# First-layer expert biases put into PSUM by ScalarE instead of by an opening matmul

## The edit

The matmul `bias` and its operands `b1_hl`, `b1_raw` and `pick` are gone. SyncE loads the item's bias row, broadcast to all 128 partitions, in two halves of 128x1024 floats (512 KB each) from DRAM. ScalarE writes each block's 128x512 biases into the block's bank ahead of its products (`seed`), adding 1 for the linear blocks, and all products of the block add to what is there. One matmul on each of banks 0 and 1 (`opened`) stands ahead of the first item.

```diff
-        b1_hl = rounded("b1_hl", "big1", 0, 2 * DFF)[:, :]
+        b1_s = big[1][:, 0:2 * DFF]
...
+        def seeds(i, b):
+
+            return seeded, i * 4 + (b + 1)
...
             sp.wait_ge(*full("ya7"))
-            for half in range(2):
-                sp.dma_start(b1_raw[half * E:(half + 1) * E, :], b1).then_inc(b1_in, 16)
...
                 if i == 1:
-                    sp.wait_ge(b1_ready, 1)
+                    for h in range(2):
+                        sp.dma_start(b1_s[:, h * DFF:(h + 1) * DFF], b1[0, h * DFF:(h + 1) * DFF].partition_broadcast(P))\
+                            .then_inc(b1_in[h], 16)
...
+            def bias_load(e, h):
+
+                sp.dma_start(b1_s[:, h * DFF:(h + 1) * DFF],
+                             b1[bass.ds(e, 1), h * DFF:(h + 1) * DFF].rearrange("o n -> (o n)").partition_broadcast(P))\
+                    .then_inc(b1_in[h], 16)
+
             def item(i):
                 now, after = expert(i), expert(i + 1)
                 for c in range(HI_AHEAD, EC):
                     load(after if BODY[c][0] else now, i, c)
+                    if c == 4:
+                        sp.wait_ge(seeded, i * 4)
+                        bias_load(now, 1)
+                    if c == 9:
+                        sp.wait_ge(*seeds(i, 1))
+                        bias_load(after, 0)
...
-            act.wait_ge(b1_in, 32)
-            linear = b1_raw[0:2 * E, :].rearrange("p (a t n) -> p a t n", a=2, t=2)[:, :, 1, :]
-            act.activation(linear, linear, ACT.Identity, bias=ones[0:2 * E, 0:1]).then_inc(b1_one, 1)
-            act.wait_ge(b1_one, 1)
-            act.wait_ge(b1_zero, 1)
-            act.activation(b1_hl, b1_raw, ACT.Copy).then_inc(b1_rounded, 1)
...
+            def seed(i, b, first=False):
+
+                if not first:
+                    act.wait_ge(l_ready if b % 2 else u_ready, i * 2 + b // 2)
+                act.wait_ge(b1_in[b // 2], i * 16 + 16)
+                src, dst = b1_s[:, b * NC5:(b + 1) * NC5], bank[b % 2][:, :]
+                if b % 2:
+                    act.activation(dst, src, ACT.Identity, bias=ones[:, 0:1]).then_inc(seeded, 1)
+                else:
+                    act.activation(dst, src, ACT.Copy).then_inc(seeded, 1)
...
                 for c in range(EC):
                     act.wait_ge(w_used, i * EC + (FIRST + c))
+                    if c in (0, 3):
+                        seed(i, 3 if c else 2)
...
+                    if c == 5:
+                        seed(i + 1, 0)
...
+                    if c == 9:
+                        seed(i + 1, 1)
...
-            dve.memset(b1_raw[2 * E:P, :], 0.0).then_inc(b1_zero, 1)
             merged_rows(1)
-            dve.wait_ge(b1_rounded, 1)
-            TT(b1_hl[E:2 * E, :], b1_raw[E:2 * E, :], b1_hl[E:2 * E, :].bitcast(F32), ALU.subtract)\
-                .then_inc(b1_ready, 1)
...
-            def pick_bias(i):
-
-                e = dve.value_load(item_e[0:1, bass.ds(i, 1)], min_val=0, max_val=E - 1)
-                dve.tensor_copy(pick, con("pick")[:, bass.ds(e, 1)].to_broadcast([P, P])).then_inc(pick_ready, 1)
...
-            def bias(b, block):
-                MM(bank[b][:, :], pick, b1_hl[:, block * NC5:(block + 1) * NC5], start=True, stop=False)
...
                     if c == L0:
-                        bias(1, 1)
+                        pe.wait_ge(*seeds(i, 1))
                     if c == G1:
-                        pe.wait_ge(u_ready, i * 2 + 1)
-                        bias(0, 2)
+                        pe.wait_ge(*seeds(i, 2))
                     if c == L1:
                         transpose_acts(i, 0)
-                        bias(1, 3)
+                        pe.wait_ge(*seeds(i, 3))
...
                         transpose_acts(i, 1)
-                        pe.wait_ge(pick_ready, i + 2)
-                        pe.wait_ge(u_ready, i * 2 + 2)
-                        bias(0, 0)
+                        pe.wait_ge(*seeds(i + 1, 0))
```

More of the change, by code:

```diff
@@ L78 @@
 _at = 0
-for _n, _w in (("ident", P), ("before", P), ("ones", P), ("expert_id", E), ("item_id", N_ITEMS + 1), ("pick", E),
+for _n, _w in (("ident", P), ("before", P), ("ones", P), ("expert_id", E), ("item_id", N_ITEMS + 1),
                ("row", 1), ("slot_id", P), ("id_hi", NT * TOPK), ("id_lo", NT * TOPK),
@@ L273, in build @@
         xe, ye = big[1][:, 3 * D:4 * D + E], big[1][:, 2 * D:3 * D]
-        b1_hl = rounded("b1_hl", "big1", 0, 2 * DFF)[:, :]
+        b1_s = big[1][:, 0:2 * DFF]
         x_hi, x_lo = (rounded(f"x_{n}", "big2", i * D, KD, P) for i, n in enumerate(("hi", "lo")))
-        b1_raw = ring[:, 11, :]
         w_hi = [rounded(f"w_hi{i}", f"big{3 + i // 2}", (i % 2) * CH, CH)[:, :] for i in range(N_HI)]
@@ L279, in build @@
         a_hi, a_lo = (rounded(f"a_{n}", "big2", (2 + i) * D, FT, P) for i, n in enumerate(("hi", "lo")))
-        pick = rounded("pick", "big0", CH + 3 * NC5, P)[:, :]
         flat_u = uT.rearrange("p c t -> p (c t)")
@@ L370, in build @@
         index_seen = sem("index_seen")
-        b1_zero, b1_in, b1_ready = sem("b1_zero"), sem("b1_in"), sem("b1_ready")
-        b1_one, b1_rounded = sem("b1_one"), sem("b1_rounded")
-        pick_ready = sem("pick_ready")
+        b1_in = [sem(f"b1_in{h}") for h in range(2)]
+        opened, seeded = sem("opened"), sem("seeded")
         w_rounded, w_split, w_used = sem("w_rounded"), sem("w_split"), sem("w_used")
@@ L525, in _ @@
                     .then_inc(landed[slot], 16)
+            sp.wait_ge(*seeds(0, 1))
+            bias_load(second, 0)
             for c in (D1, D1 + 1):
@@ L950, in _ @@
             round_first(2)
+            def seed(i, b, first=False):
[7 more added lines that the diff above has]
+                    act.activation(dst, src, ACT.Copy).then_inc(seeded, 1)
+            act.wait_ge(opened, 1)
+            seed(0, 0, True)
+            seed(0, 1, True)
             def round_rows(i, h):
@@ L1352, in _ @@
                 dve.wait_ge(sum_out[i], 16)
-            dve.tensor_copy(pick, con("pick")[:, 0:1].to_broadcast([P, P])).then_inc(pick_ready, 1)
             split_rows(0, 0)
@@ L1398, in item @@
                         combine(i, 1, L1 + 1)
-                        pick_bias(i + 1)
             split_first(2)
@@ L1708, in transpose_acts, with products, MM @@
                 last.then_inc(a_full, 1)
-            def bias(b, block):
-                MM(bank[b][:, :], pick, b1_hl[:, block * NC5:(block + 1) * NC5], start=True, stop=False)
-            def products(dst, hi, lo, k0, s, i, first, final):
+            def products(dst, hi, lo, k0, s, i, first, final, onto_seed=False):
+                def MM(*a, **k):
+                    return pe.matmul(*a, skip_group_check=onto_seed, **k)
                 w_l = w_lo[ring_slot(s)].rearrange("p (k n) -> p k n", k=KQ)
@@ L1726, in gate_up @@
             def gate_up(b, half, s, i):
-                products(bank[b][:, :], x_hi, x_lo, KQ * half, s, i, False, half == 1)
+                products(bank[b][:, :], x_hi, x_lo, KQ * half, s, i, False, half == 1, True)
             def down(d, half, s, i):
@@ L1764, in item @@
                         down(half, 1, s, i)
+            pe.wait_ge(*emptied("lg2"))
+            pe.wait_ge(*emptied("xt6"))
+            for b in range(2):
+                last = MM(bank[b][:, :], ident, cst_s[:, 0:NC5], start=True, stop=True)
+            last.then_inc(opened, 1)
             pe.wait_ge(first_ready, 1)
@@ L1776, in _ @@
             TR(b[0:1, 2 * NI:3 * NI], item_c, ident[0:NI, 0:NI]).then_inc(bank_full, 1)
-            pe.wait_ge(b1_ready, 1)
-            pe.wait_ge(pick_ready, 1)
-            bias(0, 0)
+            pe.wait_ge(*seeds(0, 0))
             for half in range(2):
@@ L1819, in _constants @@
         "item_id": np.broadcast_to(np.arange(N_ITEMS + 1), (P, N_ITEMS + 1)),
-        "pick": (i[:, None] % E == np.arange(E)) & (i[:, None] < 2 * E),
         "row": i[:, None], "slot_id": np.broadcast_to(SLOT_0 + i, (P, P)),
```

## The computation

```python
def clamped_swiglu(gu):
    x_glu = jnp.minimum(gu[..., ::2], SWIGLU_LIMIT)
    x_lin = jnp.clip(gu[..., 1::2], -SWIGLU_LIMIT, SWIGLU_LIMIT)
    return x_glu * jax.nn.sigmoid(SWIGLU_ALPHA * x_glu) * (x_lin + 1.0)
...
    def expert_block(args):
        xb, e = args                      # 128 rows of one expert
        gu = xb @ w1[e] + b1[e]           # 128x1024 @ 1024x2048 + 2048
        return clamped_swiglu(gu) @ w2[e] + b2[e]
```

## Where the time went without the edit

| what | value |
|---|---|
| time, median of 3 | 1660.92 us (1659.53 to 1663.67) |
| the profiled execution's own time | 1660.96 us |
| its span | 1659.2 us |
| TensorE busy | 1613.3 us, 97% |
| VectorE busy | 1293.4 us, 78% |
| ScalarE busy | 1039.5 us, 63% |
| moved by DMA | 478.62 MB, mean 288 GB/s |

### Profiler output for the unedited kernel

The page is one execution under the profiler, slowest core; times in us unless marked ns, Lnnn a source line. Parts: engine busy times, 40 slices in busy tenths (PEclk is TensorE's granted clock), DMA queues, the critical chain, the costliest instruction groups (busy, mean ns, idle before and its releaser), DMA issues.

```text
span 1659.2 us, 23333 instructions
## 1 busy us (share of the span) xinstructions
PE 1613.3 (97%) x7858; PEld 1341.4 (81%) x7858; DVE 1293.4 (78%) x1030; ACT 1039.5 (63%) x842; POOL 494.4 (30%) x398
## 2 busy tenths in 40 slices
PE   6999999999969999999999999999999999999996
PEld 5899888878858888888888888888888888888883
DVE  5644432266578999998999998999989999989995
ACT  4231323344247777777777777777777777777773
POOL 3969993000011222223222123222223222223221
PEclk9999999999989999999999999999999999999997
DMA  5231122135369999999999999999999999999982
GB/s 222 79 106 51 61 92 92 61 128 202 127 226 419 376 374 370 371 375 353 375 373 370 370 372 361 372 377 370 365 367 368 370 376 366 373 378 362 370 311 107
DMA packets 77378, 478.62 MB, mean 288 GB/s; under 512 B 14456, under 2 KB 14592, under 8 KB 23136
## 3 DMA queue, kind: packets, MB, share of 16 engines
q1 hardware_dynamic: 65024, 455.25, 71.9%
q0 software_dynamic: 9392, 17.08, 4.2%
q10 hardware_dynamic: 2928, 5.83, 0.9%
HBM read 471.24 MB, written 23.27 MB: 298 GB/s over the span
## 4 chain that ended last, share of the span: by engine, by line
PE 90%; DMA 4%; DVE 3%; POOL 1%; issue 1%; ACT 1%; POOLq 0%; SPq 0%; ACTq 0%; DVEq 0%
PE bank L1719 20%; PE bank L1720 20%; PE bank L1723 20%; PE bank L1458 15%; PE bank L1478 3%; DMA big<-h_rows,get 2%; PE bank L1669 2%; PE bank L1701 2%; PE bank L1711 2%; PE bank L1707 2%; PE bank L1560 1%; DVE w_lo L1046 1%; PE bank L1549 1%; DMA ring<-wt 0%; PE bank L1658 0%
## 5 line engine op out<-in xcount | busy, mean ns | idle before, releaser
L1292 DVE TENSOR_TENSOR w_lo<-ring,w_hi 128x2048 fp32r<-128x2048 f32 x384 | 873.3, 2288 | 67.4 <-ACT w_hi L939 61.9
L939 ACT ACTIVATE w_hi<-ring 128x2048 fp32r<-128x2048 f32 x384 | 737.1, 1920 | 265.4 <-PE bank L1723 265.4
L1719 PE MATMUL bank<-w_hi,x_hi 128*128 128x512 f32 x1032 | 402.9, 390 | 0.0
L1720 PE MATMUL bank<-w_hi,x_lo 128*128 128x512 f32 x1032 | 402.8, 390 | 0.0
L1723 PE MATMUL bank<-w_lo,x_hi 128*128 128x512 f32 x1032 | 276.2, 390 | 0.0
L1720 PEld LDWEIGHTS bank<-w_hi,x_lo 128*128 128x128 f32 x1032 | 193.8, 188 | 41.1
L1723 PEld LDWEIGHTS bank<-w_lo,x_hi 128*128 128x128 f32 x1032 | 193.8, 188 | 40.5
L1719 PEld LDWEIGHTS bank<-w_hi,x_hi 128*128 128x128 f32 x1032 | 194.1, 188 | 38.6
L712 POOL DMA_INDIRECT sums<-big,put x32 | 51.0, 1594 | 584.5 <-ACT big L980 584.5
L1719 PE MATMUL bank<-w_hi,a_hi 128*128 128x512 f32 x512 | 202.6, 396 | 0.0
L1720 PE MATMUL bank<-w_hi,a_lo 128*128 128x512 f32 x512 | 199.7, 390 | 0.0
(11 more groups left out here) (302 smaller groups left out, 2059.0 us busy)
## 6 DMA issues: line engine op xcount, KB each, us to landing
ring<-we SPq DMA_DIRECT2D x389, 1024.0 KB, 7.1
ring<-wt SPq DMA_DIRECT2D x33, 1024.0 KB, 4.8
big<-x ACTq DMA_DIRECT2D x8, 512.0 KB, 7.3
sums<-big SPq DMA_DIRECT2D x4, 512.0 KB, 2.8
h_rows<-big SPq DMA_DIRECT2D x4, 512.0 KB, 2.8
big<-sums SPq DMA_DIRECT2D x4, 512.0 KB, 4.8
out<-big SPq DMA_DIRECT2D x4, 512.0 KB, 2.6
big<-dmask SPq DMA_DIRECT2D x1, 1024.0 KB, 12.8
```

The lines of the kernel that those rows point to most:

```text
L939: act.activation(w_hi[hi_slot(s)], ring[:, ring_slot(s), :], ACT.Copy).then_inc(w_rounded, 1)
L1292: TT(w_lo[slot], ring[:, slot, :], w_hi[hi_slot(s)].bitcast(F32), ALU.subtract).then_inc(w_split, 1)
L1719: MM(dst, hi[:, k0 + k, :], w_h[:, k, :], start=(first and k == 0), stop=False)
L1720: MM(dst, lo[:, k0 + k, :], w_h[:, k, :], start=False, stop=False)
```

## Forecast, written ahead of the run

The prediction took TensorE to bound the 32 expert items. From 1660.9 us it took 29 us for removed matmuls and added 5 us (2 for ScalarE copies, 3 for transfers): about 1637 us, range 1629 to 1668 us.

## Measured

Change in run time: +0.52%.

| | before | after |
|---|---|---|
| median | 1660.92 us (1659.53 to 1663.67) | 1670.23 us (1667.98 to 1671.14) |
| span of the profiled execution | 1659.2 us | 1668.4 us |
| TensorE busy | 1613.3 us | 1597.4 us |
| moved by DMA | 478.62 MB | 512.16 MB |

The change made the kernel slower by 0.5%: the ratio is 1.0052, with a 95% interval of 1.0038 to 1.0067.

A forecast was written before the change was run, and what follows sets the result against it.

The forecast's parts named there:

- The four opening matmuls: Bias products on TensorE, four in each of 32 expert items; removing 128 at 0.23 us each was to save 29 us.
- Where TensorE is always busy, all of it arrives: In the expert items, TensorE busy 40.00 of 40.00 us; an item was to fall from about 35.4 to 34.5 us.
- Transfers have room for 2 to 3%: Item transfers with broadcast biases: 14.0 MB in 34.5 us needs 406 GB/s, 416 seen; 3 us charged.
- Loads run ahead, so small delays are hidden: Weight loads in the items run two to three chunks ahead, hiding most of the delay from added ScalarE steps.
- The ScalarE copies cost about 2 us in all: Four 128x512 copies an item, about 0.58 us each, lengthen the weight chunks' way to VectorE; 2 us charged in all.
- The other side: 4 KB broadcast packets slow item transfers to 385 GB/s: 36.4 us an item, about 1692 us; slower had 0.15.

## Review

### Why the prediction was wrong

The main cause of the measured outcome: the broadcast biases add 1.05 MB to the 13.1 MB that an item moves, and the transfers can't deliver that in the time that an item took. The late items take 36.0 us, where an item took 35.42 us before the change. With the items' bias loads alone left out of the changed kernel it took 1656.5 us instead of 1670.2 us, and the kernel before with the same loads added, though nobody read them, took 1665.6 us instead of 1661.4 us. And the gain that was to pay for them was not there: without those loads the kernel was 4.9 us faster than the kernel before, not 29, because a second bound, a circle through the gather of the rows, took 35.17 us an item, only 0.25 us less than TensorE's stream had taken.

Point by point:

- **The four opening matmuls are worth 29 us of TensorE's stream.** The size was right. With the bias loads taken out and the gather's index copy moved off the way, the kernel took 1632.0 us, 28.9 us less than the kernel before, and every item 34.5 us.
- **Where TensorE is always busy, all of it arrives.** This step failed first. Beside the stream of 35.4 us an item, a circle ran from an item's last results over the scatter's issue, the gate copy, the index copy and the next gather (8.7 us) to the transposes of its rows and 72 matmuls, back to the last results. It took 35.1 us in the changed kernel. It holds only one of the four opening matmuls, the one of the next item's block 0, so removing all four shortens it by 0.23 us and the stream by 0.9. Before the change it would then have been about 35.35 us (an estimate, 35.12 + 0.23), against a stream of 35.42. TensorE hardly waited in the profile before because the rows landed just as it came to them. These are the waits of its transposes for the gather between 700 and 1500 us, some 22 items, in the kernel before (us in total, times, longest us; PEld is the weight load, which overlaps the matmuls):

```profile
PEld bank L1701 <- DMA big<-h_rows,get: 2.8, 11, 0.6
...
PE bank L1701 <- DMA big<-h_rows,get: 0.2, 1, 0.2
```

Busy 40 of 40 us said which bound was first, not how far off the next was. The kernel with ScalarE's copies but without the items' bias loads had 35.17 us an item, and taking 2.3 us out of GpSimd's part of the circle gave the other 24.5 us.
- **Transfers have room for 2 to 3%: 406 GB/s are needed and 416 were seen.** This step failed as well, and it decided the sign. The charge was 3 us; measured against the kernel without the loads it was 13.7 us, of which at most about 2 us are ScalarE's wait for the bias loads. The need was also put too low: 14.16 MB in 34.5 us is 410 GB/s, not 406. The items' transfers end at 393 to 396 GB/s: 12.58 MB of weights, 1.05 MB of biases and about 0.53 MB of gather and scatter are 14.16 MB, in 36.0 us. The 416 GB/s came from a stretch in which the queue of the gathers and scatters took 1.9% of the engines' time; in the items it takes 5.5% to 6%, for 3.7% of the bytes. These are the queues of that stretch, 495 to 535 us of the kernel before (packets, MB, share of the 16 engines):

```profile
q1 hardware_dynamic: 2342, 16.31, 99.4%
q0 software_dynamic: 144, 0.28, 1.9%
```

The queue of the weights moved 16.31 MB in 99.4% of 40 us, 410 GB/s, there, and 106.23 MB in 94.4% of 280 us, 402 GB/s, in the late items. The rate also falls inside a late item just where a scatter and a gather are under way. Here the scatter's issue starts at 1029.0 us of the kernel after and takes 2.9 us, and the gathered rows have landed by 1044.3 us (busy us of PE, PEld, DVE, ACT, POOL, then granted clock, DMA share, GB/s):

```profile
1028.00:1034.00 6.00, 6.00 (x28) 4.99 (x27) 2.93 (x3) 3.18 (x4) 3.73 (x4) 1.00 1.02 427
1034.00:1040.00 6.00, 4.91 (x25) 3.82 (x24) 5.90 (x5) 4.39 (x4) 2.68 (x1) 1.00 1.02 361
1040.00:1046.00 6.00, 6.00 (x31) 4.97 (x30) 6.00 (x4) 5.43 (x5) 1.72 (x1) 1.00 1.02 357
1046.00:1052.00 6.00, 6.00 (x31) 4.97 (x30) 4.76 (x6) 4.12 (x6) 0.59 (x1) 1.00 1.01 422
```

So the gathers and scatters go with the lower rate; no run took them away. One bias load with rows of 8 KB in place of two with rows of 4 KB got back 3.4 us; other source rows got back nothing. The best stretches of 20 to 40 us show 416 to 422 GB/s, and the mixed traffic of the items settles at 393 to 396, some 6% below that. The Trainium skill, in "DMA: Bandwidth & Descriptors", section "Bandwidth", gives about 435 GB/s as the ceiling at the SBUF ports and 425 GB/s as measured for a 16 MB load with one core running. The trace agrees in so far as none of these stretches of 20 to 40 us goes above either.
- **Loads run ahead, so small delays are hidden.** True for a while, and this shaped the result. The ring hid a deficit of about 0.9 us an item (36.0 against 35.1) for ten items, while loads came to land 24 us after issue instead of 7, and then no more. By its periods the changed kernel was 3.9 us ahead of the old one after ten items and still 0.9 us after sixteen; with half as many items it would have come out about even (an estimate).
- **The ScalarE copies cost about 2 us in all.** They cost nothing that can be seen: with all of them in place an item takes the 34.5 us of TensorE's stream. The order of waits, ScalarE standing behind a late bias load, is worth at most about 2 us: with the loads in place but nobody reading them the kernel took 1668.0 us, against 1670.2 us.
- **The other side: transfers at 385 GB/s, 36.4 us an item, 1692 us.** The mechanism was named, with a rate near to the measured 393 to 396 GB/s and a period near to the measured 36.0 us. The time was too long because it let the bound hold from the first item on, where the ring's slack delays it by ten, and because 36.0 is less than 36.4. All slower outcomes together were given 0.15.

From the 1632.0 us that TensorE's stream allows, the circle leads to 1656.5 us and the items' bias loads from there to 1670.2 us. The steps of 24.5 and 13.7 us hold in this order only, as the first was measured without the loads and the second with the circle in place. (The kernels with 1632.0 and 1656.5 us ran on different chips; set against the kernel before on each, the first step is 24.0 us.) What the changed kernel takes with the indices copied early and the bias loads in place wasn't tried. As transfers set its late items in any case, it should stay well above 1632 us, which is argued and not shown.

### What to carry to other kernels

A busy share of 100% names the first bound and nothing about the second. Before pricing what is removed, walk every loop that returns to the same instruction an item later (results, scatter, gather, rows), add up its parts, and count how much of the removed work lies on it.

When a change adds bytes to a stage that already moves close to the best rate seen (370 of 416 GB/s here), take the rate from the stage's own mix of traffic, not from its best stretch. Watch the time from issue to landing along the loop: where it grows from item to item, prefetch is hiding a deficit and will stop doing so.

### What the runs showed that was not expected

- A share of 0.99 for the DMA engines went with 370 GB/s in the kernel before and 1.01 with 402 GB/s after: the share was full in both, while only one of them was bound by transfers. The time from issue to landing (7.1 us against 25 us) told them apart.
- Moving one 128x1 index copy of GpSimd (1.74 us and its issue) gave 24.5 us, 1.5% of the kernel, once the opening matmuls were gone and the items' bias loads left out.
- A broadcast of one DRAM row to 128 partitions cost about what a read of 128 distinct rows did: 6.6 and 8.0 us over the kernel before on the same chip (1668.0 and 1668.9 us).
